# Order of the four products per chunk in turned blocks: wide, wide, narrow, narrow in place of wide, narrow, wide, narrow

### What is the reference?

```python
D_MODEL = 2048; SEQ = 256; D_FF = 5632
...
    h = rmsnorm(x, g)
    parts = split_cols(h @ w_in, [DIL_W] * n_g + [DIL_W, MEM_W, MEM_W])
...
    mk, mv = split_cols(mem_n @ w_mem_kv, [MEM_W, MEM_W])
...
    g, u = jnp.split(h @ w_up, 2, axis=-1)
...
    return (jax.nn.silu(g) * u) @ w_down
```

### Which lines change?

For each chunk, the wide products of both halves are issued first, into the two banks, and then the two narrow ones. The same four products are issued with the same operands. Within each bank the order stays wide, then narrow. The last product, which signals the unit, is the same one.

```diff
                     first, last = k == 0, unit_.last and i == unit_.nk - 1
-                    for c in range(2 if block.across else 0):
-                        wh, wl = whi_u[:, i, c * P:(c + 1) * P], wlo_u[:, i, c * P:(c + 1) * P]
-                        nc.tensor.matmul(banks[c].rearrange("p (a s) -> p a s", a=2), wh, both[:, :, k, :], start=first, stop=False)
-                        ins = nc.tensor.matmul(banks[c][:, 0:S], wl, xhi[:, k, :], start=False, stop=last)
                     if block.across:
+                        for c in range(2):
+                            wide = banks[c].rearrange("p (a s) -> p a s", a=2)
+                            nc.tensor.matmul(wide, whi_u[:, i, c * P:(c + 1) * P], both[:, :, k, :], start=first, stop=False)
+                        for c in range(2):
+                            ins = nc.tensor.matmul(banks[c][:, 0:S], wlo_u[:, i, c * P:(c + 1) * P], xhi[:, k, :], start=False, stop=last)
                         continue
```

### What did one profiled run look like?

The page is one execution under the profiler, slowest core; times in us unless marked ns, Lnnn a source line. Parts: engine busy times, 40 slices in busy tenths (PEclk is TensorE's granted clock), DMA queues, the critical chain, the costliest instruction groups (busy, mean ns, idle before and its releaser), DMA issues.

```text
span 3351.9 us, 42521 instructions
## 1 busy us (share of the span) xinstructions
PE 3238.3 (97%) x17130; PEld 2744.7 (82%) x17130; DVE 2185.8 (65%) x2995; ACT 1485.8 (44%) x1936; POOL 199.8 (6%) x279
## 2 busy tenths in 40 slices
PE   7999999999999999999999999999887999999998
PEld 5888887888888888888888778877666988888786
DVE  6787778776666666666666656565656776667444
ACT  6434544454444444444444455443444444444343
POOL 1100001000010000000000100000021000000000
PEclk9999999999999999999999999999998999999999
DMA  7887667977677776777676656553444556656764
GB/s 256 274 254 231 188 195 239 313 233 249 204 246 225 226 225 215 225 225 225 217 222 212 233 192 196 172 141 95 123 147 132 175 184 188 187 185 188 232 194 158
DMA packets 470405, 688.96 MB, mean 206 GB/s; under 512 B 26272, under 2 KB 311968, under 8 KB 468928
## 3 DMA queue, kind: packets, MB, share of 16 engines
q1 hardware_dynamic: 435584, 551.89, 52.5%
q0 software_dynamic: 34624, 134.35, 12.7%
HBM read 673.55 MB, written 12.60 MB: 205 GB/s over the span
## 4 chain that ended last, share of the span: by engine, by line
PE 89%; DVE 5%; ACT 3%; issue 1%; DMA 1%; POOL 0%; SPq 0%; ACTq 0%; DVEq 0%; POOLq 0%
PE lin L587 24%; PE lin L604 15%; PE lin L606 15%; PE lin L605 15%; PE lin L588 12%; DVE wlo L1573 2%; ACT whi L987 1%; PE psS L711 1%; PE psS L733 1%; PE lin L595 1%; PE psS L552 1%; PE lin L596 1%; PE lin L597 1%; PE psM L626 1%; DVE stats L2096 0%
## 5 line engine op out<-in xcount | busy, mean ns | idle before, releaser
L1573 DVE TENSOR_TENSOR wlo<-raw,whi 128x1024 fp32r<-128x1024 f32 (+2 forms) x1056 | 1281.9, 1215 | 1054.7 <-ACT whi L987 1051.1
L987 ACT ACTIVATE whi<-raw 128x1024 fp32r<-128x1024 f32 (+2 forms) x1056 | 1106.8, 1049 | 1414.3 <-PE lin L606 796.1
L587 PE MATMUL lin<-h_both,whi 128*128 128x512 f32 x1280 | 452.3, 399 | 0.0
L588 PE MATMUL lin<-h_both,wlo 128*128 128x256 f32 x1280 | 359.5, 281 | 0.0
L587 PE MATMUL lin<-hb_both,whi 128*128 128x512 f32 x896 | 321.5, 402 | 0.0
L587 PEld LDWEIGHTS lin<-h_both,whi 128*128 128x128 f32 x1280 | 240.5, 188 | 60.1
L587 PE MATMUL lin<-hk_both,whi 128*128 128x512 f32 x768 | 276.5, 402 | 0.0
L1664 DVE SCALAR_TENSOR_TENSOR acc_x<-raw_ada,csil,acc_x 128x512 f32<-128x512 f32 x360 | 268.6, 746 | 0.0
L604 PE MATMUL lin<-whi,ha_both 128*128 128x512 f32 x640 | 257.7, 403 | 4.4 <-DVE ha_both L1603 4.4
L606 PE MATMUL lin<-whi,ha_both 128*128 128x512 f32 x640 | 250.7, 392 | 0.0
L588 PE MATMUL lin<-hb_both,wlo 128*128 128x256 f32 x896 | 250.4, 279 | 0.0
(11 more groups left out here) (532 smaller groups left out, 5792.0 us busy)
## 6 DMA issues: line engine op xcount, KB each, us to landing
raw_ada<-in_w_ada POOLq DMA_DIRECT2D x192, 512.0 KB, 5.2
raw<-in_w_up SPq DMA_DIRECT2D x176, 512.0 KB, 3.5
raw<-in_w_in_b SPq DMA_DIRECT2D x160, 512.0 KB, 4.6
raw<-in_w_in_a SPq DMA_DIRECT2D x128, 512.0 KB, 3.8
raw<-in_w_kv SPq DMA_DIRECT2D x128, 512.0 KB, 4.5
raw<-in_w_in SPq DMA_DIRECT2D x88, 512.0 KB, 3.7
raw<-in_w_down SPq DMA_DIRECT2D x88, 512.0 KB, 4.6
raw<-in_w_mem_kv SPq DMA_DIRECT2D x64, 512.0 KB, 4.7
```

The costliest lines, as they stand in the source:

```text
L587: nc.tensor.matmul(banks[c].rearrange("p (a s) -> p a s", a=2), wh, both[:, :, k, :], start=first, stop=False)
L588: ins = nc.tensor.matmul(banks[c][:, 0:S], wl, xhi[:, k, :], start=False, stop=last)
L987: return nc.scalar.activation(out, in_, ACT.Copy)
L1573: nc.vector.tensor_tensor(wlo[:, j, 0:n], raw[:, u % RAW_SLOTS, 0:n], whi[:, j, 0:n].bitcast(F32), ALU.subtract).then_inc(*split.mark(u))
```

### How long did it take before?

| | before |
|---|---|
| time, median of 3 runs (lowest, highest) | 3354.54 us (3351.93, 3355.32) |
| the profiled execution: its time, its span | 3353.2 us, 3351.9 us |
| TensorE busy, share of the span | 97% |
| VectorE, ScalarE busy | 65%, 44% |
| wide products, line 587: count | 3456 (1280 + 896 + 768 + 4 x 128) |
| narrow products, line 588: count | 3456 |
| TensorE busy from 950 to 1780 us, from 2640 to 3100 us | 830.00 of 830.00 us, 460.00 of 460.00 us |
| VectorE busy in the same stretches | 521.22 us, 317.04 us |
| granted TensorE clock in the same stretches | 1.00, 1.00 |

### Faster or slower?

The edit hardly moved the run time (-0.25%).

| | before | after |
|---|---|---|
| time, median of 13 runs each (lowest, highest) | 3353.18 us (3348.18, 3356.15) | 3344.69 us (3342.59, 3349.25) |
| ratio to before, 95% interval | | 0.9975 [0.9968, 0.9982] |
| span of the profiled execution | 3351.9 us | 3341.6 us |

The change makes the kernel 8.5 us faster, 0.25%. The interval leaves room for 6 to 11 us.

What follows compares the result with a forecast made beforehand. TensorE was taken to bound the kernel where the change acts. Halving the mixed steps would save 0.003 us x 3456 pairs, about 10 us, cut to 7.5 us, giving 3347 us, range 3329 to 3359 us.

Steps and rivals of the forecast that it cites:

- TensorE bounds the kernel there: In long turned stretches TensorE has no idle time, so a pair's gain or loss returns in the time nearly one for one.
- banks have no price: A bank change at every product has no visible price; the wide run changes banks every third product with even distances.
- each step between a wide and a narrow product carries a fixed excess: In turned blocks, if mixed steps carry the 0.006 us a pair, halving them saves 0.003 us x 3456 pairs, about 10 us.
- The sum: Turned blocks: half of 0.006 us excess saved, 0.003 us x 3456 pairs = about 10 us, cut to 7.5 us less.
- Cutting the sum of 10 us to 7.5 us: The mixed-step reading, held somewhat likelier, was cut a little; chance of a time within 0.2% was 0.38.
- The sample: Twelve pairs in a turned block, 4.24 us or 0.353 us each, against 0.347 us for their products among their own kind.
- The reading that the order changes nothing: In turned blocks the excess belongs to the wide product streaming two separate SBUF pieces; no gain; chance of within 0.2%: 0.38.
- The strongest way to the other side: Second narrow product's weight load late by 0.005 us per chunk: 9 us more, about 3363 us; chance of over 0.2% slower: 0.18.

### Why the prediction came close, and which of its steps was off

The kernel became 8.5 us faster (3353.18 to 3344.69 us, ratio 0.9975 [0.9968, 0.9982]). The forecast was 7.5 us, in a range that holds the measured time.

**The main cause.** The order of the two stream lengths, 512 and 256 columns, sets TensorE's pace in the turned blocks. In the old order, where the lengths alternate at every product, it ran at one of two paces: in stretches that nothing else interrupts, 2396 pairs of a wide and a narrow product took 353.4 ns a pair and 764 took 347.0 ns. In the new order nearly all pairs take 348.6 ns, so the dearer pace is almost gone, and the cheaper one too. Over all turned products a pair took 352.0 ns from start to start before and 348.9 ns after. 3456 pairs times 3.15 ns are 10.9 us; the profiled spans differ by 10.3 us and the medians by 8.5 us, in an interval of 6 to 11 us. The new order forced into one bank took 3345.17 us (ratio 0.9967 [0.9954, 0.9979]) with the same distances. The old order with the banks crossed took 3353.94 us (0.9995 [0.9986, 1.0004]) and kept both paces. With both products 512 columns long, the old order ran at 227 ns a product, the pace of a plain run of wide products, and with one weight part in both products it kept the excess (235.0 and 116.9 ns). What inside TensorE makes the dearer pace, and which of the two a stretch of the old order falls into, stays open.

**That TensorE bounds the kernel there, and gives the saving back one for one: right.** In the longest turned stretch, the product with `w_up` (1280 pairs), it was busy 460.00 of 460.00 us before and after, and that stretch alone shrank from 451.9 to 445.4 us. TensorE's four longest waits changed by 0.9 us in sum.

**That banks have no price: right.** The prediction inferred it from a run that changes banks at every third product. The new order changes them at every product, and forced into one bank it kept its distances to the tenth of a ns.

**That each step between a wide and a narrow product carries a fixed excess, so that half as many steps carry half of it: wrong.** From 922.8 to 972.4 us the kernel before ran 143 pairs in strict alternation at 346.7 ns each. That is no more than a pure wide step plus a pure narrow one (227.4 ns where all lengths were equal, 119.9 ns late in a run of narrow ones, in a kernel that issues all eight wide products of a unit and then its eight narrow ones; together 347.3 ns). Nor does the mean excess go with the number of mixed steps. For each round of wide and narrow products, which has two of them, it was 4.7 ns in the old order, 3.1 ns with two products of a kind in a row, and about 15 ns with eight in a row. The kernel with runs of eight took 3346.90 us (ratio 0.9975 [0.9964, 0.9985]), no less than the new order. Its mixed steps cost 227 and 120 ns, no more than like neighbours late in a run; the excess sat in the first five wide products of a run (233, 234, 230, 233 and 230 ns).

**The sum came close because its errors cancelled.** The prediction had 6 ns of excess a pair and half of it go away, 3 ns. In the mean the excess was 4.7 ns, and two thirds of it went away, 3.15 ns. The single steps were off as well. It put 227.5 ns on wide to wide, from a plain run, and in the new order it is 233.0 ns. It put 119.4 ns on narrow to narrow, and it is 115.1 ns. It left the mixed steps as they were, and wide to narrow fell from 235.0 to 233.1 ns. Prices from long pure runs don't hold in runs of two. Cutting the sum of 10 us to 7.5 us allowed for the chance that nothing changes; it is no term of the mechanism, and the distances gave 10.9 us.

**The sample was dearer than the mean.** The excess of 0.006 us was read from twelve pairs between 2699.88 and 2704.12 us, in the `w_up` stretch. All of that stretch ran at the dearer pace: four products took 706.8 ns before and 696.6 ns after, which is 6.5 us over 640 chunks. In the blocks with the operands `hb_both` and `hk_both`, 832 chunks, they took 700.6 ns before and 697.5 ns after, only 2.6 us, because about half of the pairs there (688, against 758 at the dearer pace) already ran at the cheaper pace. Twelve pairs read there at 930 us, 0.347 us each, would have shown no excess at all, and by its own rule the prediction would then have had nothing to gain. Three pairs in four ran at the dearer pace, so the odds were for a dear sample, but nothing in the prediction's rows told of two paces: that one sample pointed the right way was luck in part.

**The reading that the order changes nothing, as the excess belongs to the two-piece stream: wrong.** With 512 columns in one piece the new order took 3342.90 us, and wide to wide stayed at 233.0 ns. With equal lengths two pieces ran at 227 ns.

**The strongest way to the other side, a weight load that comes late behind the second narrow product: did not happen.** Narrow to narrow is 115.1 ns, the shortest step there. In a longer narrow run each takes 120 ns. Whether a weight load sets that pace was not isolated.

The Trainium skill, in "TensorE: Matmul & The Clock Gate", section "Back-to-back issue gap", says that the spacing of matmuls in a stream is set by the weight load and the matmul together. It gives a sustained figure of about 131 ns for 512 columns and an isolated gap of N / 2.4 + 2.5 ns, 216 ns for 512. The traces here show 227 ns for 512 columns, for float32 data in a rounded format, so neither figure fits and the measurement decides. Every product of every run here has its own weight load, so no run shows its share in the spacing.

### What carries over to other kernels?

Where TensorE is the limit and products of two stream lengths are mixed, read the pace from distances between starts in the very stretch, and compare it with pure runs of each length. Read it in more than one stretch: one order of products ran here at two paces, 353.4 and 347.0 ns a pair, and a mean or a single sample hides that. Grouping like lengths in pairs brought two thirds of the mean excess back, by holding nearly all stretches at 348.6 ns; where the old order already ran at the cheaper pace it lost a little: the 143 pairs from 922.8 us took 346.7 ns each before and 348.3 ns after. Longer groups brought no more, and the choice of banks brought nothing. When two properties change at once, as order and banks do here, two kernels that each change only one settle the matter.

### What did the runs show of the hardware that was not expected?

- Strict alternation of 512 and 256 columns has two paces, each of which repeats without a break. In the `w_up` stretch six distances recur, about 236, 113, 233, 117, 241 and 120 ns, 1060 ns for three pairs. From 922.8 to 972.4 us the wide products are all followed at 230 to 233 ns, and the narrow ones by turns at 112 or 113 and at 117 or 118 ns (346.7 ns a pair). No uninterrupted stretch shows a pace between them. What chooses the pace isn't visible in the trace.
- The distance behind a product depends on the products ahead of it too, not only on its own length and the next one. Behind one of 512 columns it is 230 to 241 ns in strict alternation, 233 ns in pairs on average, and in a run of eight it comes down from 233 to 227 ns. Behind one of 256 columns it is 112 to 120 ns in alternation, 115 ns inside a pair, and 120 ns in a run.
- Streaming two pieces of 256 columns costs no more than one of 512 (233.0 ns either way in pairs, and 227 ns with equal lengths). Accumulating several times in a row in one bank costs no more than changing banks (the same four distances).
- The recorded durations of wide products barely move (median 398 ns before, 396 ns after in the `w_up` stretch), while the distance between starts carries the whole gain.
